# A hybrid attention, state-space and expert layer on eight cores: constants generated on chip, another stored order of the weight rows, two more buffers for gathered rows, a divided search, and an earlier routing of stage two

## What was changed

- The table of constants (identity, masks, counts) is no input any more; GpSimd writes offsets by three iotas and VectorE makes the rest of them (`make_consts`), before its first work on the input.
- The weights' rows are stored in another order: partition 4q + k is read from stored row 32k + q. The bytes are the same.
- The bias rows are shifted out of on-chip memory itself and no longer by way of a scratch tensor in HBM.
- From the row transfer 22 on, the two halves of the buffer that held the list of numbers serve as two more slots.
- The second stage's numbers are searched in the first stage's list, with its own column of numbers, right after its routing (`places_before`), and then only in the second stage's half of the list; the smaller place is taken.
- LEAD goes from 14 to 12, the ids item and the places items come earlier in TensorE's order; keep_busy fills two gaps of the last tiles and not five; the root of the last norm no longer passes VectorE on its way to ScalarE.

```diff
 RING = 15
+MORE, WIDER_FROM = 2, 22
 HELD = 7
 PAIRS = SLABS // 2
+RUN = 4
...
-LEAD = 14
-IDS_AFTER = 4
-SHARED = 12
-PLACES_AFTER = 8
+LEAD = 12
+IDS_AFTER = 3
+SHARED = 11
+PLACES_AFTER = 6
...
-def constants():
-    c = np.zeros((P, CONSTS), np.float32)
-    p, q = np.arange(P)[:, None], np.arange(P)[None, :]
-    t = np.arange(TO)[None, :]
-    first = OWN - P
-    c[:, IDENT:IDENT + P] = p == q
-    c[:, FLIP:FLIP + P] = (p // TO == q // TO) & (p % TO == TO - 1 - q % TO)
-    for n, (a, b) in enumerate(((0, 0), (1, 0), (1, 1))):
-        s, u = a * P + p, b * P + q
-        c[:, CUM + n * P:CUM + (n + 1) * P] = (1.0 * ((u >= OWN) & (s >= OWN) & (s <= u))
-                                               - 1.0 * ((u < OWN) & (s > u) & (s < OWN)))
-    c[:, EYE:EYE + TO] = p % TO == t
-    c[:, TRI:TRI + TO] = (p >= first) & (p <= first + t)
-    c[:, EYE_OWN:EYE_OWN + TO] = p == first + t
-    c[:, FUTURE:FUTURE + TO] = np.where(p > first + t, np.float32(-BIG), 0)
-    c[:, PAIR:PAIR + TAIL] = p % TAIL == np.arange(TAIL)[None, :]
-    c[:, IOTA:IOTA + TOP] = np.arange(TOP)
-    return c
...
-        row_slots = [RING - 1, *((SLABS + n) % (2 * HELD) for n in range(2 * HELD))]
-        row_slot = lambda m: row_slots[m % RING]
+        row_slots, row_before = [], []
+        held = [(slot, None) for slot in (RING - 1, *((SLABS + n) % (2 * HELD) for n in range(2 * HELD)))]
+        for m in range(len(ROWS)):
+            if m == WIDER_FROM:
+                held = [(RING + n, None) for n in range(MORE)] + held
+            slot, before = held.pop(0)
+            row_slots.append(slot)
+            row_before.append(before)
+            held.append((slot, m))
...
+        row = lambda m: (ring[:, row_slots[m], :] if row_slots[m] < RING else
+                         ids[:, (row_slots[m] - RING) * D:(row_slots[m] - RING + 1) * D])
...
             if m < RING:
                 eng.wait_ge(slab_used, SLABS - 2 * HELD + m)
+            elif row_before[m] is None:
+                eng.wait_ge(rows_ready, 4)
             else:
-                table, tile = ROWS[m - RING]
+                table, tile = ROWS[row_before[m]]
...
+        def in_partitions(rows):
+            return rows.rearrange("(k q) d -> q k d", k=RUN)
...
-                sp.dma_start(slab(n), weights[0, :, n * D:(n + 1) * D]).then_inc((first_landed, pair_landed[0])[n], 16)
-            sp.dma_start(consts[:, :], consts_in).then_inc(consts_landed, 16)
+                sp.dma_start(slab(n), in_partitions(weights[0, :, n * D:(n + 1) * D])).then_inc((first_landed, pair_landed[0])[n], 16)
             sp.dma_start(wdt[:, :, :], w_dt).then_inc(wdt_landed, 16)
...
-                sp.dma_start(ring[:, at:at + 2, :].rearrange("p b d -> p (b d)"), weights[n]) \
+                sp.dma_start(ring[:, at:at + 2, :].rearrange("p b d -> p (b d)"), in_partitions(weights[n])) \
...
+            pool.iota(ident, [[1, P]], base=0, channel_multiplier=-1, allow_small_or_imprecise_dtypes=True) \
+                .then_inc(offsets_ready, 1)
+            pool.iota(const(FLIP), [[-TO, J], [1, TO]], base=1 - TO, channel_multiplier=1,
+                      allow_small_or_imprecise_dtypes=True).then_inc(offsets_ready, 1)
+            pool.iota(const(IOTA, TOP), [[1, TOP]], base=0, channel_multiplier=0, allow_small_or_imprecise_dtypes=True) \
+                .then_inc(offsets_ready, 1)
             pool.wait_ge(row_staged, 1)
-            pool.dma_start(scratch_bias, bias_row[:, :]).then_inc(bias_out, 16)
-            pool.wait_ge(bias_out, 16)
             for h in range(HEADS):
-                shifted = bass.AP(tensor=scratch_bias.tensor, offset=h * ROW, ap=[[1, TO], [1, W]])
+                line = bias_row[h:h + 1, :]
+                shifted = bass.AP(tensor=line.tensor, offset=line.offset, ap=[line.ap[0], [1, TO], [1, W]])
                 rows = slice(h % J * TO, (h % J + 1) * TO)
                 pool.dma_start(bias_up[rows, h // J, :], shifted).then_inc(bias_landed, 16)
...
+                        act.wait_ge(own_searched, 2)
...
-            act.activation(squares[:, :], ps[:, 1, :], ACT.Square, accum_out=norms[:, 3, 0:1]).then_inc(own_sq, 1)
-            root(norms[:, 3, 1:2], norms[:, 3, 2:3])
+            act.activation(squares[:, :], ps[:, 1, :], ACT.Square, scale=float(D) ** -0.5, accum_out=norms[:, 3, 0:1]) \
+               .then_inc(own_sq, 1)
+            act.wait_ge(own_ssq, 4)
+            act.activation(norms[:, 3, 2:3], ps[:, 0, 511:512], ACT.Sqrt, bias=eps[:, 0:1]).then_inc(root_ready, 1)
...
-                    turn_places()
                     add_gates(0)
                     add_gates(1)
+                    turn_places()
+                elif item == PLACES_AFTER + 3:
                     swap_rows()
-                elif item == PLACES_AFTER + 3:
                     pe.wait_ge(swapped_ready, 1)
                     add_gates(2)
                     add_gates(3)
...
-                if TILES - 6 <= n < TILES - 1:
+                if TILES - 6 <= n < TILES - 4:
                     keep_busy(2)
             own_norm(3, 0)
+            own_norm(3, 2)
...
+            def make_consts():
+                old, own = slice(0, LAST), slice(LAST, P)
+                cum = lambda n, at, count: const(CUM + n * P + at, count)
+                chained(dve.memset(cum(1, 0, P)[old, :], -1.0))
+                chained(dve.memset(cum(1, 0, P)[own, :], 0.0))
+                chained(dve.memset(cum(2, LAST, TO)[old, :], 0.0))
+                chained(dve.memset(cum(2, 0, LAST)[own, :], 0.0))
+                chained(dve.memset(const(FUTURE, TO)[old, :], 0.0))
+                dve.wait_ge(offsets_ready, 3)
+                chained(dve.tensor_scalar(cum(0, 0, P), ident, 0.0, -1.0, ALU.is_lt, ALU.mult))
+                chained(dve.tensor_scalar(cum(2, 0, LAST)[old, :], ident[old, 0:LAST], 0.0, -1.0, ALU.is_lt, ALU.mult))
+                chained(dve.tensor_scalar(cum(2, LAST, TO)[own, :], ident[own, own], 0.0, None, ALU.is_ge))
+                chained(dve.tensor_scalar(const(FUTURE, TO)[own, :], ident[own, own], 0.0, -BIG, ALU.is_lt, ALU.mult))
+                chained(dve.tensor_scalar(const(FLIP), const(FLIP), 0.0, None, ALU.is_equal))
+                settle()
+                link(dve.tensor_scalar(ident, ident, 0.0, None, ALU.is_equal))
+                chained(dve.tensor_reduce(const(EYE, TO), ident.rearrange("p (j t) -> p t j", t=TO), AX_X, ALU.add))
+                settle()
+                dve.tensor_reduce(const(PAIR, TAIL), ident.rearrange("p (i n) -> p n i", n=TAIL), AX_X, ALU.add) \
+                   .then_inc(consts_ready, 1)
+                dve.wait_ge(consts_ready, 1)
+            make_consts()
...
+            def places_before():
+                own = slice(half_ids, half_ids + TOP)
+                link(dve.tensor_copy(ids[:, own], eidf[:, 1, :]))
+                for half in range(2):
+                    ks = slice(8 * half, 8 * half + 8)
+                    dve.max_index(first[:, 1, ks], eidf[:, 1, ks], ids[:, 0:half_ids + TOP]).then_inc(own_searched, 1)
+                dve.wait_ge(own_searched, 2)
+                link(dve.tensor_copy(firstf[:, 1, :], first[:, 1, :]))
+                link(dve.tensor_scalar(near[:, :], firstf[:, 1, :], float(half_ids), 2.0 * half_ids, ALU.is_ge, ALU.mult))
+                link(dve.tensor_tensor(near[:, :], near[:, :], firstf[:, 1, :], ALU.add))
             def first_places(stage, between=None):
                 for half in range(2):
                     if half and between is not None:
                         between()
                     ks = slice(8 * half, 8 * half + 8)
-                    seen = (stage * TOP + 8 * half + 8) * P
-                    link(dve.max_index(first[:, stage, ks], eidf[:, stage, ks], ids[:, 0:seen]))
-                    link(dve.tensor_copy(firstf[:, stage, ks], first[:, stage, ks]))
+                    seen = ids[:, stage * half_ids:stage * half_ids + (8 * half + 8) * P]
+                    if stage:
+                        link(dve.max_index(later[:, ks], eidf[:, 1, ks], seen))
+                        link(dve.tensor_copy(firstf[:, 1, ks], later[:, ks]))
+                        link(dve.scalar_tensor_tensor(out=firstf[:, 1, ks], in0=firstf[:, 1, ks], scalar=float(half_ids),
+                                                      in1=near[:, ks], op0=ALU.add, op1=ALU.min))
+                        chained(dve.tensor_copy(first[:, 1, ks], firstf[:, 1, ks]))
+                    else:
+                        link(dve.max_index(first[:, 0, ks], eidf[:, 0, ks], seen))
+                        link(dve.tensor_copy(firstf[:, 0, ks], first[:, 0, ks]))
                     at = stage * TOP + 8 * half
...
+            places_before()
...
-            first_places(1, between=lambda: add_parts(0))
+            first_places(1)
+            settle()
+            add_parts(0)
             picks()
             count_repeats()
             gates_by_token()
+            places(0)
```

(81 more changed lines are left out.)

## The program it belongs to

```python
q = (hf @ wq).reshape(t, PEER_HEADS, 2, PEER_QDIM // 2)
sc = jnp.einsum('thcd,hckd->thck', q, subkeys)
v1, i1 = lax.top_k(sc[:, :, 0], 16); v2, i2 = lax.top_k(sc[:, :, 1], 16)
top_s, pos = lax.top_k(v1[..., :, None] + v2[..., None, :], 16)   # over the 256 sums
eidx, gates = cidx[pos], softmax(top_s)                           # 128 experts for a token
pre = jnp.einsum('td,tkd->tk', xb, u_tab[eidx])                   # rows of 2048 numbers
out = jnp.einsum('tk,tkd->td', gelu(pre) * gates, v_tab[eidx])
return rms_norm(x + out, final_norm)
```

## Baseline

| | |
|---|---|
| median of 3 runs | 445.96 us (444.48 to 458.68) |
| profiled execution, time | 443.81 us |
| profiled execution, span of the slowest core | 441.9 us (cores 434.9 to 441.9) |
| TensorE busy | 378.9 us (86%) |
| VectorE busy | 157.2 us (36%) |
| DMA moved | 140.83 MB, mean 319 GB/s |
| HBM read | 150.90 MB, 342 GB/s over the span |

### Its profile

The page is one execution under the profiler, slowest core; times in us unless marked ns, Lnnn a source line. Parts: engine busy times, 40 slices in busy tenths (PEclk is TensorE's granted clock), DMA queues, the critical chain, the costliest instruction groups (busy, mean ns, idle before and its releaser), DMA issues.

```text
span 441.9 us, 9020 instructions; the slowest of 8 cores (434.9 to 441.9 us)
## 1 busy us (share of the span) xinstructions
PE 378.9 (86%) x3884; PEld 259.4 (59%) x3884; DVE 157.2 (36%) x370; ACT 107.6 (24%) x218; POOL 70.2 (16%) x81
## 2 busy tenths in 40 slices
PE   5899999999998999946555588999899999887575
PEld 5688787777754767831222256877766666654111
DVE  1727433222544122210300755496443334332001
ACT  2202201200055210000000026785533332333000
POOL 0001200000000000000100047332134544431000
PEclk8696999999999999988687878999999999999769
DMA  7999999999999999999999889999999999999980
GB/s 194 324 332 338 324 341 341 337 340 331 344 341 331 337 346 334 336 337 346 331 351 335 311 260 306 328 338 330 325 332 333 301 336 331 334 329 336 321 294 32
DMA packets 16701, 140.83 MB, mean 319 GB/s; under 512 B 3359, under 2 KB 3913, under 8 KB 4685
## 3 DMA queue, kind: packets, MB, share of 16 engines
q1 hardware_dynamic: 6862, 82.66, 55.5%
q0 software_dynamic: 9504, 56.45, 38.7%
q10 hardware_dynamic: 296, 1.14, 0.9%
HBM read 150.90 MB, written 0.27 MB: 342 GB/s over the span
## 4 chain that ended last, share of the span: by engine, by line
PE 60%; DMA 29%; DVE 5%; issue 3%; ACT 2%; SPq 0%; DVEq 0%; POOLq 0%; ACTq 0%
PE ps L647 16%; DMA ring<-in_v_tab,swapped 9%; PE ps L979 9%; DMA ring<-in_weights 8%; DMA ring<-in_u_tab,wanted 7%; PE ps L634 6%; PE ps L991 5%; PE ps L882 3%; PE ps L1064 3%; PE ps L860 3%; DMA ring<-in_x_t 3%; DMA ring<-in_u_tab,eidx 3%; PE ps L701 2%; PE ps L903 2%; PE ps L785 1%
## 5 line engine op out<-in xcount | busy, mean ns | idle before, releaser
L647 PE MATMUL ps<-xg,ring 128*128 128x256 f32 x320 | 75.3, 395 | 5.0 <-DMA ring<-in_weights 3.6
L647 PEld LDWEIGHTS ps<-xg,ring 128*128 128x128 f32 x320 | 62.3, 197 | 17.8 <-DMA ring<-in_weights 3.8
L979 PEld LDWEIGHTS ps<-consts,ring 128*128 128x128 f32 x512 | 56.2, 143 | 25.7 <-issue 11.1
L979 PE MATMUL ps<-consts,ring 128*128 128x128 f32 x512 | 65.3, 280 | 6.7 <-DMA ring<-in_u_tab,wanted 4.4
L1064 PE MATMUL ps<-ring,vx 128*32 128x512 f32 x256 | 38.3, 672 | 8.2 <-DMA ring<-in_v_tab,swapped 7.0
L435 POOL DMA_INDIRECT ring<-in_u_tab,wanted x28 | 28.0, 998 | 41.1 <-PE ps L979 17.5
L634 PE MATMUL ps<-ring,uq 128*32 128x256 f32 x256 | 20.8, 477 | 14.7 <-DMA ring<-in_weights 13.9
L577 ACT ACTIVATE vx<-ps 128x512 f32<-128x512 f32 x44 | 24.4, 600 | 28.1 <-PE ps L979 28.0
L577 ACT ACTIVATE conv<-ps 128x512 f32<-128x512 f32 x44 | 24.7, 598 | 22.5 <-PE ps L979 22.4
L435 POOL DMA_INDIRECT ring<-in_v_tab,swapped x24 | 24.1, 1002 | 28.2 <-PE ps L979 17.0
L414 POOL IOTA rs_row<- 128x128 f32 x1 | 0.2, 242 | 167.9 <-DVE uq L1383 167.9
(11 more groups left out here) (276 smaller groups left out, 441.5 us busy)
## 6 DMA issues: line engine op xcount, KB each, us to landing
ring<-in_weights SPq DMA_DIRECT2D x37, 2048.0 KB, 29.5
ring<-in_x_t SPq DMA_DIRECT2D x4, 512.0 KB, 12.1
ring<-in_weights SPq DMA_DIRECT2D x2, 1024.0 KB, 12.0
conv<-in_subkeys ACTq DMA_DIRECT2D x1, 1024.0 KB, 14.3
ring<-in_u_tab,wanted POOLq DMA_INDIRECT x28, 29.3
consts<-in_consts_in SPq DMA_DIRECT2D x1, 424.0 KB, 15.9
ring<-in_v_tab,swapped POOLq DMA_INDIRECT x24, 34.5
hops<-scratch_bias POOLq DMA_DIRECT2D x8, 32.0 KB, 10.6
```

The source lines that it names most:

```text
L647: last = pe.matmul(ps[:, m % 2, 0:W], slab(n)[:, c * P:(c + 1) * P], xg[:, c, :], start=(c == 0), stop=(c == NC - 1))
L979: last = pe.transpose(ps[:, turn_bank(4 * at + q), i * P:(i + 1) * P], ring[:, row_slot(m), c * P:(c + 1) * P], ident)
```

## Measured

Run time went down by 1.5%.

| | before | after |
|---|---|---|
| median of 4 runs | 452.32 us (444.48 to 461.28) | 438.87 us (437.60 to 439.48) |
| profiled execution: time, span of the slowest core | 443.81, 441.9 us | 437.60, 435.8 us |
| DMA moved, mean rate (slowest core) | 140.83 MB, 319 GB/s | 141.75 MB, 325 GB/s |

The ratio of the comparable runs is 0.9854, 95% interval 0.9804 to 0.9903. Against the 445.96 us of the forecast that is 439.4 us, a gain of 1.5%; forecast were 440.4 us and 1.2%.

What follows compares the result with a forecast made beforehand. It took the kernel as bound by its 16 DMA engines to about 430 us and summed 1.3 + 0.5 + 2.1 + 1.7 = 5.6 us, from 445.96 to 440.4 us, with a range of 433.5 to 446.0 us.

Steps and rivals of the forecast that it cites:

- the stored order: Weights' transfers, 82.66 MB or 245 us: engines read neighbouring rows at once; rate likeliest 0.7% higher, 1.7 us gained.
- the constants: Input transfers: 424 KB of constants go, at 338 GB/s some 1.3 us gained.
- the shorter norm: Last norm at the kernel's end: one small step leaves it, 0.2 us gained.
- the slots: Two more row slots: with the search they can only even out the engines, 0.5 us together.
- the hole: Transfers at 254 to 260 us, DMA share 0.74: comes from the first stage's picks, which the change leaves alone.
- several cases: Weights' rate under the new order: likeliest 0.7% more; 3% more gives 435 us; 4% less gives about 452 us.
- the generation is free: Start of VectorE: some fourteen small instructions make the constants while it would wait for input, costing nothing.
- The search: Second stage: longest piece of 4.42 us halves, numbers ready about 5 us sooner; with the slots only 0.5 us gained.
- Three fillers fewer: Last tiles on TensorE: three of five fillers of 0.71 us go, 1.9 us gained if those rows have landed.
- The proviso: Last tiles: the removed fillers are worth 1.9 us only if those tiles' rows have landed.

Runs made afterwards that it cites:

- all three kernels with the new order: On one chip: the whole change (440.19 us), the change without the two additional slots (span -0.2 +- 1.0 us against it), and with five fillers (+1.6 +- 0.9 us).
- the next runs: The whole change again (span -5.8 +- 0.8 us against the kernel before), and against it: old stored order +2.4, no additional slots -0.2, five fillers +1.6 us.
- the last two: Stored order alone and constants on chip alone, each the only change to the kernel before: spans -2.65 +- 0.8 us and -2.6 +- 1.0 us.

## Review

### Why the prediction was right, and where a term was off

**The main cause.** The transfers end sooner, because there are fewer bytes ahead of them and the weights come at a higher rate. In the two profiled executions the last gathered row landed at 430.7 us before and at 425.3 us after (means of the eight cores), 5.4 us sooner, and the mean span fell by 5.1 us, from 438.1 to 433.0. The removed fillers of TensorE keep the end from using up part of that. Over undisturbed pairs of cores, those at a granted clock of 0.90 or more, the whole change takes 5.8 +- 0.8 us from a core's span. With the old stored order put back 2.4 +- 1.1 us of it returned, with the three fillers put back 1.6 +- 0.9 us, and making the constants on chip alone took 2.6 +- 1.0 us from the kernel before. The three add up to 6.6 us with a width of about 1.7, which agrees with the whole; they come from two chips, so the sum is a check and no exact account.

**Where luck had a part.** The measured ratio of 0.9854 (0.9804 to 0.9903) puts the time at 439.4 us beside the 440.4 forecast, a gain of 6.5 us beside 5.6. The sum came out closer than its terms: the stored order and the constants gave more than forecast, the shorter norm under 0.1 us of 0.2, the slots nothing clear of noise, and part of the difference between the two profiles is a hole in the transfers that two cores had before and that seems to come and go. In later executions the ratio of the same two kernels was 1.0016 (0.9925 to 1.0107); in the executions behind it the granted clock differed between the kernels, and there only the spans of undisturbed pairs agree with the forecast (5.8 us, 1.3%).

**The bound.** The prediction took the kernel as bound by its 16 DMA engines to about 430 us and let engines' work count only in the hole and at the end. It held: the last row landed at 430.7 us, and from 12 to 400 us the engines' busy share in the stretches compared was 0.96 to 1.01 on every core, before and after, but for 0.91 and 0.93 on two cores of the kernel before from 236 to 280 us.

**The stored order.** Forecast was a rate 0.7% higher and 1.7 us, as the likeliest of several cases. With the old order put back, the mean rate of eight cores fell from 344.6 to 342.3 GB/s and from 342.6 to 340.1 in the two weight stretches, 0.7% each (0.4 to 1.1% against all three kernels with the new order), and the span grew by 2.4 us; the order alone took 2.65 +- 0.8 us from the kernel before. The engines are fully busy with both orders, and the mean packet of 16 KB took 759 and 762 ns with the new and 766 and 768 with the old one, so it is the speed of a packet and not a wait. The size isn't settled: in the first pair of profiles the packets fell by less, from 775 to 773 and from 772 to 769 ns, and where each was the only change to the kernel before, the order alone showed 0.3 to 0.4% more rate than the constants alone. The prediction counted all 82.66 MB of the queue as weights; the 76 slabs are 79.7 MB, which changes its term by less than 0.1 us. Why the address order does this was only argued in the prediction (engines reading neighbouring rows at once) and no run isolates it. In a page of the Trainium skill, DMA: Bandwidth & Descriptors (section Latency and other measured facts), copies between HBM tensors with per-partition row pitches of 512 KiB and more, powers of two, lose rate, with aliasing of HBM channels as an inference. The rows here are 16 KB apart in memory, and the old order lost only 0.7%, so this kernel is no case of the large losses reported there. The Trainium skill's HBM Reference (section Specifications) gives about 358 GB/s to each of two cores that share a domain; the weight stretches here lie at 332 to 349 GB/s (but for two cores of one execution, at 293 to 338 and a clock of 0.82), below that, which agrees but does not show the limit.

**The constants.** The step that was mis-sized: 1.3 us were forecast from 424 KB at the mean rate, and 2.6 +- 1.0 us measured on seven undisturbed pairs. The packets themselves fill 1.4 us. An estimate from the time at which the weights' last packet ended, less what the order gives, puts the constants at about 1 us in one pair of profiles and about 2 in another. So they lie between the forecast and twice it, and the remainder over the bytes isn't settled. That the generation is free was right: it ends at 3.95 us, and VectorE's input work starts at 6.89 us with and without it.

**The search and the slots.** The last numbers of stage two come 12.4 us after its routing and no longer 17.2 us, near the 5 us forecast, while the DMA share around them was 0.99 already. The 0.5 us given to this and the slots can't be told from nothing: without the slots the span was 0.2 +- 1.0 us shorter. The gathered rows did come faster after the change, 331.1 GB/s against 327.1 from 300 to 400 us (means of eight cores), and without the slots 328.8 against 333.1 on another chip. The search and the earlier items were not undone alone; the sum of the other parts leaves room for about 1 us from them.

**The hole.** The prediction gave the hole at 254 to 260 us to the first stage's picks and said that the change leaves it alone. In the profile after it is gone (324 GB/s against 249 on core 7), and yet it was probably not the change that closed it: before, only cores 7 and 2 had it (303 and 298 GB/s from 236 to 280 us; the other six 323 to 332), and in the kernels with nothing changed but the stored order or but the constants no core lay below 330 and 323 GB/s there, though their picks are as before. So it seems to come and go, but the kernel before was profiled only once, and the cause was not found. In the mean of eight cores the stretch went from 322.1 to 330.6 GB/s, worth about 1.1 us at these rates (an estimate). Core 7 was the slowest core of the profile before, and so part of the 6.1 us between the two profiled spans is this hole and probably not the change.

**The end.** Three fillers fewer were forecast at 1.9 us and measured at 1.6 +- 0.9. The proviso, that the rows must have landed, was the right one: on core 1 after the last four tiles waited for rows, and there fillers would have fitted into the waits, while on core 3 four tiles ran as one block of 3.64 us where with fillers they come every 1.64 us. It also accounts for why the first pair of profiles shows no shorter end. With five fillers, before, seven of eight cores ended 7.0 to 7.6 us after their last row, and with two fillers six cores ended 7.0 to 7.1 us after it: on core 0 before, the five tiles behind a filler still waited 0.15 to 1.06 us for their rows, so those fillers cost nothing. The fillers have a price once the rows come sooner: core 3, whose last row landed first, at 421.8 us, needed 11.5 us from there with two of them. The shorter norm was forecast at 0.2 us and gave less than 0.1: from the square to the first scaling it is 2.25 us after (430.39 to 432.64) and 2.31 us before (436.49 to 438.80). VectorE's own small instruction still stands ahead of the reciprocal, beside ScalarE's root now and not before it, and TensorE has eight more small products, 0.31 us and not 0.24.

### What to carry to other kernels

Where the DMA engines are busy all the time, count bytes and packet speed first: a table that can be made in idle time and an address order that lets packets run 0.7% faster were worth more here than 5 us taken from a search. Work that is there to keep a clock up has a price exactly where data is no longer late, so look at every core's last tiles and not at one core's. A hole in the slowest core's profile has to be looked for on the other cores before it is put into a sum.

### What the runs showed of the hardware

- With the old stored order and a share of 1.00, the 16 DMA engines gave 335 GB/s (12 to 120 us, means of eight cores) in the profile of the kernel before, 342 on the chip of the next runs and 340 on that of the last two. That spread of 2% is about three times the effect of the stored order, so rates are to be compared on one chip.
- Dropping 424 KB of rows of 3.4 KB from the start gave 2.6 +- 1.0 us in the spans where their packets fill 1.4 us of the engines, and 1 to 2 us in the end of the weights. Why it may be more than the packets is open.
- With the engines busy all the time in both, a packet of 16 KB took 766 to 768 ns with the old stored order and 759 to 762 with the new one (means of eight cores, one chip).
- In one execution with two slots fewer and a granted clock of 0.87, cores 4 to 7 fell to 319 to 327 GB/s from 300 to 400 us, and cores 0 to 3 at the same clock kept 333 to 334.
